# The last norm split before its factor is known, the factor applied where the up projection leaves PSUM, and the first convolution tap on ScalarE

**Profile.** How to read it: one execution, slowest core, us unless ns; L and a number is a source line. 1 busy time by engine, 2 the same in 40 slices (tenths; PEclk the granted TensorE clock), 3 DMA queues, 4 the chain that set the end, 5 groups by cost and what they waited for, 6 DMA issues and landing times. The chain is left out here.

```text
span 1879.4 us, 33817 instructions
## 1 busy us (share of the span) xinstructions
PE 1697.0 (90%) x13060; PEld 1542.2 (82%) x13060; DVE 949.1 (51%) x1543; ACT 704.8 (38%) x1502; POOL 662.6 (35%) x346
## 2 busy tenths in 40 slices
PE   6999995786997999879997799989998799999999
PEld 5999993455997999536665699988797799999999
DVE  4476766996611352157773313552223568777300
ACT  3333336884611331145551233333412333333221
POOL 2344434663343333125441243011143244444443
PEclk9999998888999999879998899999998899999999
DMA  4223216442222432230003323644423222232233
GB/s 141 69 89 91 95 60 211 169 145 101 79 90 70 147 103 94 94 108 28 1 0 96 118 91 113 225 135 168 180 89 124 61 86 89 91 95 93 70 93 119
DMA packets 60239, 193.65 MB, mean 103 GB/s; under 512 B 6934, under 2 KB 19734, under 8 KB 56726
## 3 DMA queue, kind: packets, MB, share of 16 engines
q1 hardware_dynamic: 58838, 190.30, 30.5%
q10 hardware_dynamic: 1312, 2.14, 0.3%
HBM read 174.47 MB, written 22.14 MB: 105 GB/s over the span
## 5 line engine op out<-in xcount | busy, mean ns | idle before, releaser
L254 POOL TENSOR_TENSOR mm_ring<-mm_raw,mm_ring 128x1024 fp32r<-128x1024 f32 x94 | 229.0, 2438 | 487.9 <-ACT mm_ring L231 364.2
L264 PE MATMUL up_pp<-h,mm_ring 128*128 128x260 f32 x2016 | 244.0, 284 | 3.0 <-POOL mm_ring L254 3.0
L264 PEld LDWEIGHTS up_pp<-h,mm_ring 128*128 128x128 f32 x2016 | 243.8, 189 | 3.2 <-ACT up_conv_s L2850 3.2
L231 ACT CAST mm_ring<-mm_raw 128x1024 fp32r<-128x1024 f32 x106 | 111.1, 1049 | 335.1 <-PE up_pp L264 231.0
L264 PE MATMUL ssd_pp<-h,ssd_ring 128*128 128x260 f32 x1920 | 233.8, 285 | 3.0 <-POOL ssd_ring L254 3.0
L264 PEld LDWEIGHTS ssd_pp<-h,ssd_ring 128*128 128x128 f32 x1920 | 233.2, 190 | 3.2 <-ACT gates_raw L515 3.2
L264 PE MATMUL up_pp<-act_t,mm_ring 128*128 128x260 f32 x1344 | 165.7, 286 | 7.5 <-POOL mm_ring L254 7.5
L264 PEld LDWEIGHTS up_pp<-act_t,mm_ring 128*128 128x128 f32 x1344 | 165.3, 192 | 7.9 <-issue 7.9
L254 POOL TENSOR_TENSOR ssd_ring<-mixed,ssd_ring 128x1024 fp32r<-128x1024 f32 x42 | 102.4, 2440 | 170.0 <-ACT ssd_ring L231 153.6
L264 PE MATMUL nq_pp<-h,nq_ring 128*128 128x260 f32 x960 | 122.5, 289 | 10.4 <-POOL nq_ring L254 10.4
L264 PEld LDWEIGHTS nq_pp<-h,nq_ring 128*128 128x128 f32 x960 | 119.5, 192 | 11.3 <-issue 10.5
(11 more groups left out here) (424 smaller groups left out, 3103.3 us busy)
## 6 DMA issues: line engine op xcount, KB each, us to landing
mm_raw<-in_w_up SPq DMA_DIRECT2D x44, 512.0 KB, 3.7
mixed<-in_w_ssd SPq DMA_DIRECT2D x42, 512.0 KB, 3.5
mem_ring<-in_mem_kv SPq DMA_DIRECT2D x16, 1024.0 KB, 6.0
ms_raw<-in_w_ssd_merge SPq DMA_DIRECT2D x24, 512.0 KB, 3.5
mm_raw<-in_w_mkv_qm SPq DMA_DIRECT2D x24, 512.0 KB, 3.7
nq_raw<-in_w_qk SPq DMA_DIRECT2D x20, 512.0 KB, 3.7
sc_seg<-cum_rows SPq DMA_DIRECT2D x16, 512.0 KB, 4.9
mixed<-in_ssd_state SPq DMA_DIRECT2D x16, 512.0 KB, 4.2
```

The costliest lines, as they stand in the source:

```text
L231: act.copy(self.ring[:, b % 2, 0], self.raw[:, b % 2]).then_inc(self.high, 1)
L254: pool.tensor_tensor(self.ring[:, u, 1], self.raw[:, u], self.ring[:, u, 0].bitcast(F32), ALU.subtract).then_inc(self.low, 1)
L264: last = pe.matmul(out(n), self.ring[:, b % 2, wn, k], x[:, xn, chunk + k, part], start=start and k == 0 and wn + xn == 0, stop=stop and k ...
```

**Old kernel.**

| what | value |
|---|---|
| median of three runs | 1879.28 us |
| the profiled execution: its time | 1881.37 us |
| the profiled execution: its span | 1879.4 us |
| TensorE busy | 1697.0 us (90%) |
| VectorE busy | 949.1 us (51%) |
| ScalarE busy | 704.8 us (38%) |
| GpSimd busy | 662.6 us (35%) |
| mean granted clock of TensorE | 0.951 |
| high part of a weight piece, ScalarE (L231) | 1049 ns each |
| low part of a weight piece, GpSimd (L254) | 2438 ns each |
| evacuation of a half by ScalarE (L2849) | 591 ns each |
| first tap of a half by VectorE (L2920) | 1443 ns each |
| square of a chunk by ScalarE (L2814) | 633 ns each |

**Task.**

```python
x = x + mixed @ w['w_out']
u = rmsnorm(x, w['norm_ffn']) @ w['w_up']        # x * rsqrt(mean(x^2) + EPS) * g
u, ffn_conv_new = causal_dwconv(u, ffn_conv_prev, w['ffn_conv_w'], w['ffn_conv_b'])   # width 3
x = x + (jax.nn.silu(u[..., :D_FF]) * u[..., D_FF:]) @ w['w_down']
```

**Change tried.** The high and low parts of `h` are made of `x` times the gain alone, tile by tile, while the output projection still runs. The first pair of up tiles is multiplied ahead of the matmul with ones, whose PSUM place moves to the last of the buffers (`pp[:, 1, 1]`). The factor `r` is multiplied in as VectorE moves each up tile from PSUM to `pad`, which ScalarE did before. ScalarE now computes the first tap of the convolution and its bias, which VectorE did before; it copies the sample columns from `pad` and no longer from PSUM.

```diff
--- before.py
+++ after.py
@@ -2714,7 +2714,7 @@
     with ExitStack() as ctx:
         s = Stage(nc, ctx)
         split = act_t[:, :, FC - KC:FC, :]
-        sq, n2 = spare[:, 0:2], spare[:, 2:4]
+        sq = spare[:, 0:2]
         acc = spare[:, 4:8].rearrange("p (a b) n -> p a b n", a=2)
         sq_sum = s.sb("nf_sq_sum", [P, COLS])
         r = s.sb("nf_r", [P, COLS])
@@ -2724,15 +2724,16 @@
         tails = s.sb("up_tails", [P, FC, 2, FCONV - 1])
         conv_s = s.sb("up_conv_s", [P, FC, 2, DEC * FCONV])
         pp = s.ps("up_pp", [P, 2, 2, 2, 512])
-        po, pd, total = pp[:, 0], pp[:, 0], pp[:, 1, 0]
+        po, pd, total = pp[:, 0], pp[:, 0], pp[:, 1, 1]
         src_high, src_low, loaded, added = (s.sem("po_" + v) for v in ("src_high", "src_low", "loaded", "added"))
-        squared, gathered, summed, logged, scaled, normed, high, low = (s.sem("nf_" + v) for v in (
-            "squared", "gathered", "summed", "logged", "scaled", "normed", "high", "low"))
+        squared, gathered, summed, logged, scaled, high, low = (s.sem("nf_" + v) for v in (
+            "squared", "gathered", "summed", "logged", "scaled", "high", "low"))
+        tapped = s.sem("up_tapped")
         evacuated, convolved, silued, dve_order, state_landed, stored, made, out_high, out_low = (
             s.sem("up_" + v) for v in (
                 "evacuated", "convolved", "silued", "dve", "state_landed", "stored", "made", "out_high", "out_low"))
         finished, y_stored = s.sem("pd_finished"), s.sem("pd_stored")
-        PER_HALF = 1 + 1 + (FCONV - 1) + 1 + 1 + 1
+        PER_HALF = 1 + (FCONV - 1) + 1 + 1 + 1
         TILE = 2 * PER_HALF - 1
         block = ctx.enter_context(nc.Block())
 
@@ -2765,20 +2766,22 @@
             for t in range(2, KC):
                 pe.wait_ge(added, t - 1)
                 w_out.multiply(pe, t // 2, t % 2, lambda n: po[:, t % 2, n, 0:HALF], split, 0, HALF_PARTS)
+            pe.wait_ge(evacuated, 1)
+            pe.wait_ge(added, KC)
+            w_up.multiply_pair(pe, lambda b, n: pp[:, 0, b, n, 0:HALF], h, HALF_PARTS, low)
             pe.wait_ge(gathered, KC - 1)
             for n, part in enumerate(HALF_PARTS):
                 mm = pe.matmul(total[:, n, 0:HALF], c["ones"][:], sq_sum[:, part], start=True, stop=True)
             mm.then_inc(summed, 1)
 
-            pe.wait_ge(evacuated, 1)
-            w_up.multiply_pair(pe, lambda b, n: pp[:, 0, b, n, 0:HALF], h, HALF_PARTS, low)
-
-            def expand(i, u):
+            def expand(i, u, first=False):
                 pe.wait_ge(evacuated, i * 2 + (u + 1))
                 for m in range(2):
+                    if first and m == 1:
+                        pe.wait_ge(logged, 1)
                     w_up.multiply(pe, i, 2 * u + m, lambda n: pp[:, u, m, n, 0:HALF], h, 0, HALF_PARTS)
 
-            expand(0, 1)
+            expand(0, 1, True)
             with pe.Fori(1, FC // 2) as i:
                 for u in range(2):
                     expand(i, u)
@@ -2813,29 +2816,45 @@
                     act.wait_ge(gathered, t - 2)
                 act.activation(sq[:, t % 2, :] if t else sq_sum[:], x[:, t, :], ACT.Square).then_inc(squared, 1)
 
+            def take_high(t):
+                act.wait_ge(added, t + 1)
+                act.activation(h[:, 0, t, :], x[:, t, :], ACT.Copy, scale=c["norm_ffn"][:, t:t + 1]).then_inc(high, 1)
+
             for t in range(KC):
                 w_out.write_ahead(act, t // 2, t % 2, t // 2 == KC // 2 - 1)
                 if t >= 2:
+                    take_high(t - 2)
                     square(t - 2)
+            take_high(KC - 2)
             square(KC - 2)
             w_up.write_first_after(act, w_out)
+            take_high(KC - 1)
             square(KC - 1)
             act.wait_ge(summed, 1)
             act.activation(halves(r[:]), total[:, :, 0:HALF], ACT.Ln, scale=1.0 / D_MODEL,
                            bias=c["eps"][:, 0:1]).then_inc(logged, 1)
             act.wait_ge(logged, 1)
             act.activation(r[:], r[:], ACT.Exp, scale=-0.5).then_inc(scaled, 1)
-            for k in range(KC):
-                act.wait_ge(normed, k + 1)
-                act.copy(h[:, 0, k, :], n2[:, k % 2, :]).then_inc(high, 1)
             act.preload_act_table(ACT.Silu)
             act.wait_ge(state_landed, 16)
 
-            def join(t, u):
+            def silu(t, u):
                 act.wait_ge(convolved, t + 3)
                 act.activation(sil[:, u, :], acc[:, u, 0, :], ACT.Silu).then_inc(silued, 1)
+
+            def join(t, u):
                 act.wait_ge(made, t + 1)
                 act.copy(act_t[:, 0, bass.ds(t, 1), :].rearrange("p a n -> p (a n)"), sil[:, u, :]).then_inc(out_high, 1)
+
+            def first_tap(t, u):
+                wt = at(c["ffn_conv_w"], t)
+                act.wait_ge(evacuated, t + 3)
+                for m in range(2):
+                    tap = m * (FCONV + 1)
+                    act.activation(acc[:, u, m, PROMPT], pad[:, u, m, 0:SEQ], ACT.Identity, scale=wt[:, tap:tap + 1],
+                                   bias=wt[:, tap + FCONV:tap + FCONV + 1])
+                act.copy(conv_s[:, bass.ds(t, 1), :, :].rearrange("p a m (s k) -> p (a m) s k", k=FCONV)[
+                    :, :, :, FCONV - 1], pad[:, u, :, FCONV - 1 + SEQ:]).then_inc(tapped, 1)
 
             def turn(i, last, first=False):
                 for u in range(2):
@@ -2843,17 +2862,15 @@
                     w_up.write_ahead(act, i, u, last)
                     if last and u:
                         w_down.write_first_after(act, w_up)
-                    w_up.finished(act, i, u)
-                    act.wait_ge(convolved, t + 1)
-                    for m in range(2):
-                        act.copy(halves(pad[:, u, m, FCONV - 1:]), pp[:, u, m, :, 0:HALF])
-                    act.copy(conv_s[:, bass.ds(t, 1), :, :].rearrange("p a m (s k) -> p (a m) s k", k=FCONV)[
-                        :, :, :, FCONV - 1], pp[:, u, :, 1, HALF - DEC:HALF]).then_inc(evacuated, 1)
+                    if not (first and u == 0):
+                        silu(t - 1, 1 - u)
+                    first_tap(t, u)
                     if not (first and u == 0):
                         join(t - 1, 1 - u)
 
             turn(0, False, first=True)
             tile_loop(act, 1, FC // 2, turn)
+            silu(FC - 1, 1)
             join(FC - 1, 1)
 
             def turn_down(i, last):
@@ -2876,29 +2893,23 @@
                     dve.wait_ge(gathered, t - 1)
                 dve.tensor_tensor(sq_sum[:], sq_sum[:], sq[:, t % 2, :], ALU.add).then_inc(gathered, 1)
 
+            def split_chunk(k):
+                dve.wait_ge(high, k + 1)
+                dve.scalar_tensor_tensor(out=h[:, 1, k, :], in0=x[:, k, :], scalar=c["norm_ffn"][:, k:k + 1],
+                                         in1=h[:, 0, k, :].bitcast(F32), op0=ALU.mult, op1=ALU.subtract).then_inc(low, 1)
+
             for t in range(KC):
                 w_out.finished(dve, t // 2, t % 2)
                 dve.tensor_tensor(halves(x[:, t, :]), po[:, t % 2, :, 0:HALF], halves(x[:, t, :]), ALU.add).then_inc(
                     added, 1)
+                if t >= 1:
+                    split_chunk(t - 1)
                 if t >= 3:
                     gather(t - 2)
+            split_chunk(KC - 1)
             gather(KC - 2)
             gather(KC - 1)
-
-            def split_chunk(k):
-                dve.wait_ge(high, k + 1)
-                dve.tensor_tensor(h[:, 1, k, :], n2[:, k % 2, :], h[:, 0, k, :].bitcast(F32), ALU.subtract).then_inc(
-                    low, 1)
-
             dve.wait_ge(scaled, 1)
-            for k in range(KC):
-                if k >= 2:
-                    dve.wait_ge(low, k - 1)
-                dve.scalar_tensor_tensor(out=n2[:, k % 2, :], in0=x[:, k, :], scalar=c["norm_ffn"][:, k:k + 1],
-                                         in1=r[:], op0=ALU.mult, op1=ALU.mult).then_inc(normed, 1)
-                if k:
-                    split_chunk(k - 1)
-            split_chunk(KC - 1)
             dve.wait_ge(convolved, 2)
 
             def product(t, u):
@@ -2910,19 +2921,24 @@
                 hi, lo = (act_t[:, n, bass.ds(t, 1), :].rearrange("p a n -> p (a n)") for n in range(2))
                 dve.tensor_tensor(lo, sil[:, u, :], hi.bitcast(F32), ALU.subtract).then_inc(out_low, 1)
 
+            def evacuate(t, u, i):
+                w_up.finished(dve, i, u)
+                for m in range(2):
+                    ins = dve.tensor_tensor(halves(pad[:, u, m, FCONV - 1:]), pp[:, u, m, :, 0:HALF], halves(r[:]), ALU.mult)
+                ins.then_inc(evacuated, 1)
+
             def convolve(t, u):
-                dve.wait_ge(evacuated, t + 3)
+                dve.wait_ge(tapped, t + 1)
                 wt = at(c["ffn_conv_w"], t)
                 cs = conv_s[:, bass.ds(t, 1), :, :].rearrange("p a m (s k) -> p (a m) s k", k=FCONV)
                 for m in range(2):
```

(8 more changed lines are left out.)

**Forecast.** TensorE was taken to set the pace up to the last norm and in the up loop; the handover between them: 3.7 + 12.8 + 7.6 = 24.1 us against 27.4, saving 3.3 less perhaps 0.3, giving 1876.2 us, range 1873.3 to 1879.3.

**After the run.** Run time stayed within half a per cent, down by 0.3%.

The changed kernel takes 1872.96 us (median of 7 runs, 1870.67 to 1877.65), the kernel before, measured alongside, 1878.84 us (median of 7, 1877.99 to 1880.67). The ratio is 0.997, with a 95% interval from 0.9958 to 0.9981: between 3.6 and 7.9 us faster. The profiled execution has a span of 1870.2 us and a mean granted clock of 0.956, against 1879.4 us and 0.951 before.

The account below looks back on a forecast made before the run.

Parts of the forecast that it names:

- the pair waits for its second low weight part: After the output projection: GpSimd's second low part for the first up tile lands some 3.7 us after the projection's end.
- the pair's matmuls: First up tile: its matmuls need 12 to 13 us, 12.8 in the sum, the first ones at 0.50 of the clock.
- sum, Ln, Exp, table load, cast and low part: Between first and second up tile: 1.2, Ln and Exp 1.35, 1.28, 1.05, 2.44, with hops about 7.6 us; before, 3.0.
- The danger named: Output projection: VectorE's splits wait for ScalarE, updates slip past about 1 us slack, six tiles stall some 1 us: 1882 us.
- The full clock: First up tile's matmuls: were they to keep the full clock, 2 us more would be saved; not in the sum.
- taking two evacuations and giving away two first taps a tile: Up loop, VectorE: it has room there (evacuations 0.70 us each), TensorE sets the pace, so nothing changes at the end.

**Why the prediction was wrong.**

The forecast was 1876.2 us, a gain of about 3 us, with a range down to 1873.3; the kernel takes 1872.96 us, a gain of 5.9 us (3.6 to 7.9). The direction and most of the mechanism held. One term was mis-sized, and one step was wrong.

**The main cause: the first up tile no longer waits for the norm's factor.** Its two weight pieces, gate and value (the pair, 96 matmuls), are multiplied ahead of the channel sum, and that shortens the way from the last update of the output projection to the second up tile from 27.4 to 22.2 us. With only the first convolution tap put back on VectorE and the norm's part kept, this stretch took 22.16 us again and the kernel 1876.12 us: ratio 0.9983 (0.9973 to 0.9992), 3.2 us of gain (1.5 to 5.1), where the trace has 5.3 us in this stretch.

**What held.** The forecast added up three terms: the pair waits for its second low weight part until 3.7 us after the output projection (it was 3.9); the pair's matmuls take 12.8 us; sum, Ln, Exp, table load, cast and low part stand between the pair and the next tile for 7.6 us (it was 7.2, from 1485.65 to 1492.85). So 0.2 us more and 0.4 us less in the outer terms, and most of the time saved ahead of the pair does come back as those two waits. The danger named was that VectorE's updates slip behind its new splits and the output projection stalls. They did slip: the sixth tile's update began at 1463.83, by my estimate 4.7 us behind that tile's matmuls (two tiles of 5.77 us ahead of the end at 1470.65). But TensorE never stood still between 1434.30 and 1470.65. It was close: this update frees the last tile's place in PSUM and ended at 1464.52, and the last tile must, by the same estimate, have begun at 1464.9.

**The mis-sized term: the pair's matmuls, 12.8 us.** Their first ones were expected at 0.50 of the clock, because before the change they had run so behind pauses of 5.0 and 3.7 us. Now the pauses were 1.31 and 1.71 us, the granted clock stayed at 1.00, and the 90 matmuls behind the second one took 11.02 us, 1.8 us less. The full clock had been named as a way to save 2 us more and left out of the sum. That the pause matters here was shown by moving ScalarE's first two casts for the up projection behind its last copy and square: a pause of 6.45 us ahead of the same pair brought the low clock back, its 96 matmuls took 14.3 us instead of 12.0, and the kernel lost its whole gain (1879.46 us against 1879.51 of the kernel before). The page "TensorE: Matmul & The Clock Gate" of the Trainium skill (Part 1) says that the clock is at 1.2 GHz by default after idleness and is released by activity. The traces of this stretch agree: 0.50 behind pauses of 4.96, 6.32 and 6.45 us, 1.00 behind those of 1.31 and 1.71 us.

**The step that was wrong: that taking two evacuations and giving away two first taps a tile changes nothing at the end.** It was put at 0 us. That was read from the up loop, where the next tile's matmuls hide the convolution. The last tile has none behind it. Both ScalarE's cast of the third down piece and the last tile's low part wait for its convolution, and TensorE waited 3.85 us for them. Now SiLU of the last tile begins 1.2 us sooner after the down projection's start, the pause is 2.65 us, and the clock stayed at 1.00 behind it: 19.1 us to the first down update where it was 22.5. With only the first tap put back on VectorE the pause was 3.76 us and the stretch 21.7 us, so the tap is what shortened it. With the norm as before, the first tap on ScalarE and SiLU put ahead of the evacuation, the pause was 3.13 us and the stretch 19.55 us. That is 0.7 to 1.2 us of pause, and in these executions some 2 us more because the clock stayed up.

The times alone bear the second step out only weakly. The kernel with that part and the norm as before took 1878.85 against 1879.51 us (ratio 0.9991, 0.9982 to 1.0: nothing to 3.4 us), and the intervals with and without the first tap on ScalarE overlap (0.9958 to 0.9981, and 0.9973 to 0.9992). The norm's part by itself came out at 1876.12 us, next to the forecast for the whole; a saving of 3 us and one of 5 us in the first stretch both lie within its interval.

**What stays open.** Of the 9.2 us between the two profiled executions 3.3 are not in the medians. Two things in the traces scatter by as much. One is the time at which the output projection ends, from 1470.5 to 1473.2 us over six traces; most of that was there at its first matmul, from 1417.0 to 1421.1 us, ahead of anything that was changed. The other is the clock behind pauses of 3 to 4 us. In how many executions the clock stays up behind either pause was not measured, so how much of the 5.9 us is clock and how much is waiting is open.

**What to carry to other kernels.**

A loop in which an engine has room says nothing about its last turn: where a loop ends, follow its last tile to whatever the next stage needs, because there a microsecond of the side engines' chain can be a microsecond of pause (here 1.2 us of it were). Price a pause ahead of matmuls with the clock behind it: at the first handover a pause of 6.45 us cost another 2.3 us, two of 1.31 and 1.71 us cost nothing. And when a norm's factor is moved out of the way, look for what takes its place; here it was two weight parts ahead of the first tile's matmuls and a chain of ScalarE work behind them.

**What the runs showed of the hardware.**

The clock behind a pause of about 3 us is not settled. Behind a pause of 3.01 us in all three kernels, the second up tile's first 7 to 8 us had a mean of 0.76 in the kernel before, 0.78 in it with first tap and SiLU changed alone, and 1.00 in it with only the third down cast moved. Longer pauses of 3.31, 3.76 and 3.85 us between the up loop and the down projection were all followed by low stretches; 3.13 and 2.65 us were not.

Nor is the length of the pause the whole matter. Far ahead of the change, where TensorE works in short bursts, a pause of 1.78 us was followed by a low stretch in the kernel before; of the 4.40 us that end with this pause, TensorE had been busy for 2.38. Timeline of TensorE, then its windows:

```profile
410.45 2.63 PE L935 MATMUL sc_pyd<-sc_xdt,sc_m 128*128 128x64 f32 x16 [1.78 <-DVE sc_yx L1046]
```

```profile
406.00:410.40 4.40, 2.38 (x13) 1.00 0.42 121
410.50:414.50 4.00, 4.00 (x18) 0.64 0.32 131
```

VectorE got busier, though the first taps that it gave away had taken it longer than the evacuations that it took over. In the up loop, windows of all engines of before and then of the changed kernel (busy of PE, PEld, DVE, ACT, POOL):

```profile
1510.00:1720.00 210.00, 210.00 (x1750) 210.00 (x1750) 164.72 (x286) 77.96 (x127) 86.40 (x37) 1.00 0.29 92
```

```profile
1510.00:1720.00 210.00, 210.00 (x1750) 210.00 (x1750) 186.48 (x294) 87.95 (x128) 87.65 (x37) 1.00 0.28 92
```

The lines view of VectorE says where it went, first in the loop of before and then in the changed one, 234 us each (last columns: busy, mean ns of one, idle before):

```profile
L2920 DVE TENSOR_SCALAR ot<-up_pad,c_rest 128x512 f32<-128x512 f32 x40 | 61.3, 1532 | 0.0
L2926 DVE SCALAR_TENSOR_TENSOR ot<-up_pad,c_rest,ot 128x512 f32<-128x512 f32 x78 | 58.6, 752 | 12.2 <-DVE up_prod L2922 2.9 <-DVE ot L2926 2.6
L2906 DVE TENSOR_TENSOR up_sil<-up_sil,ot 128x520 f32<-128x520 f32 x20 | 28.2, 1409 | 40.2 <-ACT up_sil L2836 40.2
```

```profile
L2942 DVE SCALAR_TENSOR_TENSOR ot<-up_pad,c_rest,ot 128x512 f32<-128x512 f32 x80 | 98.3, 1228 | 5.7 <-DVE ot L2942 2.9
L2917 DVE TENSOR_TENSOR up_sil<-up_sil,ot 128x520 f32<-128x520 f32 x20 | 49.3, 2465 | 6.4 <-ACT up_sil L2843 6.4
L2927 DVE TENSOR_TENSOR up_pad<-up_pp,nf_r 128x520 f32<-128x520 f32 x40 | 26.1, 694 | 15.3 <-PE up_pp L264 15.3
```

The first taps (61.3 us) are gone and the evacuations (26.1 us) have come. But the product of the halves takes 2465 ns a piece where it took 1409, and the later taps 1228 ns where they took 752, because some now begin beside a GpSimd op (2.4 us each) and end only after it. In the changed loop one tap that began 0.4 us into such an op took 2.65 us, and the one ahead of it, alone, 0.75 us. Before, it was the first tap that met the GpSimd op: one took 2.75 us beside it, and alone 0.54. The evacuation, whose one input is in PSUM and the other in SBUF, keeps its 694 ns. The page "SBUF — State Buffer" of the Trainium skill (Who interferes with whom) has the rule: a VectorE instruction with two SBUF inputs and a GpSimd instruction that reads SBUF exclude each other. The traces agree for the product and the later taps, which have two inputs in SBUF. It cost nothing in the loop, since TensorE was at 210.00 of 210 us in both.
